# Memory products, queries, cross attention and its projection put in one woven order; memory keys turned instead of projected twice

## What was changed

There is now one list of units, `cross_plan`, and TensorE, ScalarE and VectorE go through it in the same order. Memory tiles stand between query tiles; the remaining query tiles and the first 24 projection tiles stand between scores and values of the heads. The transposed projection of the prompt's keys is left out: the keys made for the output are copied to bf16 and turned on TensorE (`kraw`). Values and sums have one set of banks (4, 5, 6) instead of two, scores have banks 2 and 3, and there are four tiles for the exponentials instead of three. The squares for the second feed-forward's first two norms have places of their own, and their second block has its own rates (`rsf`). The four weight blocks of the memory products have a semaphore each. The loads of the output weights, of the cached keys and values and of the feed-forward's first weights hang on other events. Two buffers of the earlier attention stage (`nt`, `od`) are moved, and a wait on `d_sout` falls away there. Behind the loads the diff shows new lines alone; what they take the place of (`pe_mem`, `pe_cross`, `act_cross`, `dve_cross`, `pe_mem_cached` and their like) stands in the kernel above. The functions `pe_query` and `dve_cross_out` hold the same instructions as the loops that they come from.

```diff
-    OWN = {("f", 1, 0), ("f", 1, 1), ("m", 1024), ("m", 1536), ("m", 2048), ("c", 1536)}
+    OWN = {("f", 1, 0), ("f", 1, 1), ("m", 1024), ("m", 1536), ("m", 2048), ("c", 1536), ("f", 2, 0), ("f", 2, 1)}
 
     def norm_sq(self, key, kc):
 
 
+        if key == ("c", 1536):
+            return self.q(kc, 1536, 2048)
         if key[0] == "f" and key in self.OWN:
-            return self.sq8[key[2]][kc]
-        if key == ("c", 1536):
-            return self.sqc[kc]
+            return self.sq8[key[2]][kc] if key[1] == 1 else self.q(kc, 512 * key[2], 512 * key[2] + 512)
         if key in self.OWN:
             return self.sqm[kc + 8 * (key[1] == 1536)] if key[1] < 2048 else self.sql[:, 128 * kc:128 * kc + 128]
         return self.sq[kc % 2]
 
     def norm_rs(self, key):
-        return self.rsm if key == ("m", 1536) else self.rsx if key == ("mem", 0) else self.rs
+        return self.rsm if key == ("m", 1536) else self.rsf if key == ("f", 2, 1) else self.rsx if key == ("mem", 0) else self.rs
...
-            G["c_pv"].wait_ge(e, 47)
+            G["c_pv"].wait_ge(e, 23)
...
-        if f == 2:
-            for (b, c0, c1) in self.ffn_blocks(0):
-                G["p_res"].wait_ge(e, (3, 7, b))
-                self.act_norm(e, ("f", f, b), lambda kc: self.h(kc, c0, c1), c1 - c0)
...
+    def pe_proj_tile(self, e, which, n):
+        G = self.G
+        tiles = self.proj_tiles(which)
+        oc, bi = tiles[n]
+        half, o = oc // 4, oc % 4
+        c0, c1 = TB[bi]
+        turns = 3 if which == 2 else 2
+        if n >= turns:
+            G["p_res"].wait_ge(e, (which,) + tiles[n - turns])
+        for kc in range(KC):
+            lhs, slot = self.proj_w(which, kc, half, o)
+            G[slot].wait_ge(e, ("p", which))
+            m = e.matmul(self.proj_bank(which, n)[:, 0:c1 - c0], lhsT=lhs, rhs=self.proj_src(which, kc, c0, c1), start=kc == 0, stop=kc == KC - 1)
+        m.then_inc(G["p_mm"].sem, G["p_mm"].up((which, oc, bi)))
 
     def proj_bank(self, which, n):
-        banks = self.proj_banks(which)
-        return self.ps[banks[n % len(banks)]]
-
-    def proj_banks(self, which):
-        return (4, 5) if which == 3 else (6, 0, 1)
+        if which == 2:
+            return self.ps[(6, 0, 1)[n % 3]]
+        return self.ps[(5 if n >= 24 else 0) + n % 2]
...
-        else:
-            G["d_sout"].wait_ge(e, 5)
...
+        for i, n in enumerate(self.MEM):
...
+    MEM = [6, 7, 4, 5, 0, 2, 1, 3]
+
+    def mem_last(self, slot):
+        return self.MEM[6 + slot]
...
-        for c in (2, 3, 0, 1):
-            if c == 2:
+        for c in (3, 2, 0, 1):
+            if c == 3:
                 G["n_xn"].wait_ge(e, ("mem", 0))
...
-        G["c_tmm"].wait_ge(e, 3)
+        wv = self.W["w_co"].rearrange("(k p) n -> p k n", p=128)
+        for half in range(2):
+            G["c_tmm"].wait_ge(e, 3 if half else 5)
+            if half:
+                for s in range(2):
+                    g = G["d_mv%d" % (s + 1)]
+                    e.dma_start(out=self.mvt[1 + s][:, :].rearrange("p (t c) -> p t c", c=1024), in_=self.cmv[s].rearrange("(t p) c -> p t c", p=128)
+                                ).then_inc(g.sem, g.up(0))
+            g = G["d_cw%d" % half]
+            e.dma_start(out=self.cwo[half][:, :].rearrange("p (k n) -> p k n", n=512),
+                        in_=wv[:, :, half * 512:(half + 1) * 512]).then_inc(g.sem, g.up(("p", 3)))
+        G["q_mm"].wait_ge(e, (7, 3))
         for s in range(2):
             e.dma_start(out=self.ckraw[s][:, :].rearrange("p (t c) -> p t c", c=1024), in_=self.cmk[s].rearrange("(t p) c -> p t c", p=128)
                         ).then_inc(G["d_ckraw"].sem, G["d_ckraw"].up(s))
-        for s in range(2):
-            g = G["d_mv%d" % (s + 1)]
-            e.dma_start(out=self.mvt[1 + s][:, :].rearrange("p (t c) -> p t c", c=1024), in_=self.cmv[s].rearrange("(t p) c -> p t c", p=128)
-                        ).then_inc(g.sem, g.up(0))
-        G["c_tmm"].wait_ge(e, 7)
-        wv = self.W["w_co"].rearrange("(k p) n -> p k n", p=128)
-        for half in range(2):
-            g = G["d_cw%d" % half]
-            e.dma_start(out=self.cwo[half][:, :].rearrange("p (k n) -> p k n", n=512),
-                        in_=wv[:, :, half * 512:(half + 1) * 512]).then_inc(g.sem, g.up(("p", 3)))
...
+    def pe_mem_tile(self, e, n):
+        G = self.G
+        i, c, tt = self.MEM.index(n), n // 2, n % 2
+        tv = self.mem_w(c)[:, :].rearrange("p (k n) -> p k n", n=512)
+        G["d_mw%d" % c].wait_ge(e, c)
         G["n_xn"].wait_ge(e, ("mem", 0))
...
+        if i >= 2:
+            G["c_tput"].wait_ge(e, self.MEM[i - 2])
+        for kc in range(KC):
+            m = e.matmul(self.ps[2 + i % 2][:, :], lhsT=self.mn[:, kc * 256 + tt * 128:kc * 256 + (tt + 1) * 128],
+                         rhs=tv[:, kc, :], start=kc == 0, stop=kc == KC - 1)
+        m.then_inc(G["c_tmm"].sem, G["c_tmm"].up(n))
+
+    def act_mem_tile(self, e, n):
+        G = self.G
+        i = self.MEM.index(n)
+        G["c_tmm"].wait_ge(e, n)
+        if i >= 2:
+            G["d_mo%d" % (i % 2)].wait_ge(e, self.MEM[i - 2])
+            G["c_mcast"].wait_ge(e, self.MEM[i - 2])
+        e.activation(out=self.mstg[i % 2][:, :], in_=self.ps[2 + i % 2][:, :], func=AF.Copy
+                     ).then_inc(G["c_tput"].sem, G["c_tput"].up(n))
+
+    def dve_mem_tile(self, e, n):
+        G = self.G
+        i, half, tt = self.MEM.index(n), n // 2 % 2, n % 2
+        G["c_tput"].wait_ge(e, n)
+        if n >= 4:
+            G["c_tmm"].wait_ge(e, 7)
+            dst = self.mvt[0][:, tt * 1024 + half * 512:tt * 1024 + (half + 1) * 512]
+        else:
+            if tt == 1:
+                G["c_ktr"].wait_ge(e, 0)
+            dst = self.kraw[:, half * 512:(half + 1) * 512]
+        e.tensor_copy(out=dst, in_=self.mstg[i % 2][:, :]).then_inc(G["c_mcast"].sem, G["c_mcast"].up(n))
+
+    def pe_mem_keys(self, e, i):
+
+        G = self.G
+        ms, tt = i // 2, i % 2
+        if ms:
+            G["d_ckraw"].wait_ge(e, 1)
+        else:
+            G["c_mcast"].wait_ge(e, 2 + tt)
+        if i:
+            G["c_kput"].wait_ge(e, i - 1)
+        else:
+            G["n_ln"].wait_ge(e, ("c", 1536))
+        src, o = (self.ckraw[ms - 1], tt * 1024) if ms else (self.kraw, 0)
+        ptv = self.ps[7][:, :].bitcast(BF16)
+        for kc in range(KC):
+            t = e.transpose(ptv[:, kc * 128:(kc + 1) * 128], src[:, o + kc * 128:o + (kc + 1) * 128], self.idb[:, :])
+        t.then_inc(G["c_ktr"].sem, G["c_ktr"].up(i))
+
+    def dve_mem_keys(self, e, i):
+        G = self.G
+        ms, tt = i // 2, i % 2
+        G["c_ktr"].wait_ge(e, i)
+        e.tensor_copy(out=self.raw(self.mkT[ms], 0, 128, tt * 128, [[256, 8], [1, 128]]),
+                      in_=self.ps[7][:, :].bitcast(BF16).rearrange("p (k t) -> p k t", t=128)
+                      ).then_inc(G["c_kput"].sem, G["c_kput"].up(i))
...
+    def cross_plan(self):
+
+
+        plan = [("query", n) for n in range(8)]
+        for i in range(8):
+            plan.append(("query", 8 + i))
+            if i % 2:
+                plan.append(("mem", self.MEM[i // 2]))
+        plan.append(("norm", 0))
+        behind = {0: ("mem", 0), 1: ("mem", 2), 3: ("keys", 0), 4: ("mem", 1), 5: ("mem", 3), 7: ("keys", 1)}
+        for i in range(8):
+            plan.append(("query", 16 + i))
+            if i in behind:
+                plan.append(behind[i])
+        for it in range(16):
+            kind, n = ("query", 24 + 2 * it) if it < 8 else ("proj", 2 * it - 16)
+            plan += [("scores", it), (kind, n)]
+            if it:
+                plan.append(("values", it - 1))
+            if it in (12, 13):
+                plan.append(("keys", 2 * it - 22))
+            plan.append((kind, n + 1))
+            if it in (12, 13):
+                plan.append(("keys", 2 * it - 21))
+        for it in range(16, 24):
+            plan += [("scores", it), ("proj", it), ("values", it - 1)]
+        plan.append(("values", 23))
+        return plan + [("proj", n) for n in range(24, 40)]
+
+    def cross_set(self, it):
+        ms, c0, c1 = self.QSETS[it // 4]
+        return ms, it % 4, c0, c1, c1 - c0
...
+    def pe_cross_scores(self, e, it):
+        G = self.G
+        ms, hh, c0, c1, w = self.cross_set(it)
+        kT = self.mkT[ms][:, :].rearrange("p (k t) -> p k t", t=256)
+        tiles = [n for n, (oc, bi) in enumerate(self.query_tiles()) if TB[bi][0] <= c0 < TB[bi][1]]
+        for on_act in range(2):
+            done = [n for n in tiles if self.query_on_act(n) == bool(on_act)]
+            if done:
+                G["q_put_act" if on_act else "q_put_dve"].wait_ge(e, done[-1])
+        G["c_kput"].wait_ge(e, 2 * ms + 1)
+        if it == 0:
+            G["c_tput"].wait_ge(e, 3)
+        for kt in range(2):
+            if it:
+                G["c_ex"].wait_ge(e, (it - 1, kt))
+            for dc in range(2):
```

(166 more changed lines are left out.)

311 lines of the change are left out of this document (58 added, 253 removed).

## The computation

```python
def mem_kv(mem, g_mem, w_ck, w_cv):
    bsz = mem.shape[0]
    m = rmsnorm(mem, g_mem)
    mk = (m @ w_ck).reshape(bsz, N_MEM, N_MEM_HEADS, MEM_HEAD_DIM)
    mv = (m @ w_cv).reshape(bsz, N_MEM, N_MEM_HEADS, MEM_HEAD_DIM)
    return mk, mv

def cross_attend(h, g_cross, w_cq, w_co, mk, mv):
    bsz, L, _ = h.shape
    q = (rmsnorm(h, g_cross) @ w_cq).reshape(bsz, L, N_MEM_HEADS, MEM_HEAD_DIM)
    s = jnp.einsum('bqhd,bkhd->bhqk', q.astype(F32), mk.astype(F32)) * (MEM_HEAD_DIM ** -0.5)
    p = jax.nn.softmax(s, axis=-1)
    o = jnp.einsum('bhqk,bkhd->bqhd', p, mv.astype(F32)).reshape(bsz, L, D_MODEL)
    return o.astype(h.dtype) @ w_co
...
        hp = hp + merge_groups(yp_ssm, yp_att, w_out[l])
        mkp, mvp = mem_kv(mem_prompt, g_mem[l], w_ck[l], w_cv[l])
        hp = hp + cross_attend(hp, g_cross[l], w_cq[l], w_co[l], mkp, mvp)
        xp = ffn_half(hp, g_ffn2[l], w_ffn2_gu[l], w_ffn2_d[l])
...
        hs = hs + cross_attend(hs, g_cross[l], w_cq[l], w_co[l], cache_mem_k[l], cache_mem_v[l])
```

## Where the time went without the edit

| what | value |
|---|---|
| time, median of 3 | 1946.01 us |
| profiled execution, its own time | 1938.58 us |
| its span (slowest core, core 3) | 1937.0 us |
| spans of the 8 cores | 1916.2 to 1937.0 us |
| TensorE matmuls, busy | 1778.7 us (92%), 11676 |
| VectorE, ScalarE busy | 749.8 us (39%), 639.1 us (33%) |
| chain that ended last | TensorE 75%, ScalarE 7%, VectorE 6% |
| query tiles (L2827), busy | 59.8 us, 320 matmuls |
| cross projection (L1914) from 1335.97 us on | until 1409.25 us, the sums of squares among them |

### One profiled run, no edit

The page is one execution under the profiler, slowest core; times in us unless marked ns, Lnnn a source line. Parts: engine busy times, 40 slices in busy tenths (PEclk is TensorE's granted clock), DMA queues, the critical chain, the costliest instruction groups (busy, mean ns, idle before and its releaser), DMA issues.

```text
span 1937.0 us, 31845 instructions; the slowest of 8 cores (1916.2 to 1937.0 us)
## 1 busy us (share of the span) xinstructions
PE 1778.7 (92%) x11676; PEld 910.6 (47%) x11676; DVE 749.8 (39%) x1658; ACT 639.1 (33%) x1165; POOL 207.6 (11%) x291
## 2 busy tenths in 40 slices
PE   6899999999999898798888889877999999999997
PEld 3354444554354463365655534423344444555555
DVE  3222132342328978343676353133522222222233
ACT  4222211211222232487878433153211121111222
POOL 1112000110018012010110000000011200011000
PEclk9999999999999988599998999988999999999999
DMA  7677805553028433764875322153048870355222
GB/s 167 100 116 99 113 1 125 71 67 45 0 29 214 57 102 107 140 85 83 137 115 121 67 44 44 30 101 44 1 55 98 104 103 1 44 66 66 44 87 88
DMA packets 189283, 153.98 MB, mean 79 GB/s; under 512 B 15762, under 2 KB 173580, under 8 KB 188092
## 3 DMA queue, kind: packets, MB, share of 16 engines
q0 software_dynamic: 152896, 91.93, 36.1%
q1 hardware_dynamic: 36236, 60.01, 10.3%
HBM read 209.57 MB, written 33.51 MB: 125 GB/s over the span
## 4 chain that ended last, share of the span: by engine, by line
PE 75%; ACT 7%; DVE 6%; issue 4%; DMA 3%; POOL 2%; SPq 1%; ACTq 0%; DVEq 0%; POOLq 0%
PE pp L742 17%; PE pp L713 16%; PE pp L706 16%; PE pp L1914 6%; PE pp L2356 3%; PE pp L2827 3%; PE pp L2295 2%; ACT sq L572 2%; ACT P L2426 2%; PE pp L884 2%; PE pp L600 2%; POOL s5et L1357 1%; DVE s5yt L1798 1%; POOL s5E L1357 1%; PE pp L1017 1%
## 5 line engine op out<-in xcount | busy, mean ns | idle before, releaser
L706 PE MATMUL pp<-xn,wg 128*128 128x512 bf16 (+1 forms) x1760 | 363.8, 348 | 6.2 <-DVE xn L608 3.8
L713 PE MATMUL pp<-xn,wu 128*128 128x512 bf16 (+1 forms) x1760 | 361.7, 348 | 2.8 <-DMA wu<-w_ffn_gu 2.8
L742 PE MATMUL pp<-h,wd 128*128 128x512 bf16 (+1 forms) x1760 | 334.9, 352 | 5.8 <-DVE h L811 3.8
L811 DVE TENSOR_TENSOR h<-pp,sg 128x512 bf16<-128x512 f32 (+1 forms) x220 | 134.7, 612 | 487.2 <-PE pp L713 458.8
L767 ACT ACTIVATE sg<-pp 128x512 bf16<-128x512 f32 (+1 forms) x220 | 117.2, 533 | 492.4 <-PE pp L706 488.6
L706 PEld LDWEIGHTS pp<-xn,wg 128*128 128x128 bf16 x1760 | 159.3, 98 | 174.3 <-issue 13.4
L742 PEld LDWEIGHTS pp<-h,wd 128*128 128x128 bf16 x1760 | 158.9, 99 | 174.6 <-issue 17.0
L713 PEld LDWEIGHTS pp<-xn,wu 128*128 128x128 bf16 x1760 | 159.7, 98 | 170.5 <-issue 6.1
L2426 ACT ACTIVATE P<-pp,kb 128x768 bf16<-128x768 f32 (+2 forms) x204 | 162.1, 828 | 42.0 <-PE pp L2295 19.4
L830 DVE SCALAR_TENSOR_TENSOR hT<-pp,hT 128x512 f32<-128x512 f32 (+1 forms) x80 | 48.5, 610 | 241.3 <-PE pp L742 241.3
L665 POOL DMA_DIRECT2D wg<-w_ffn_gu x44 | 39.1, 888 | 871.0 <-PE pp L713 786.1
(11 more groups left out here) (333 smaller groups left out, 1847.0 us busy)
## 6 DMA issues: line engine op xcount, KB each, us to landing
wg<-w_ffn_gu POOLq DMA_DIRECT2D x44, 512.0 KB, 6.5
wu<-w_ffn_gu POOLq DMA_DIRECT2D x44, 512.0 KB, 8.5
hT<-hsc SPq DMA_DIRECT2D x8, 1088.0 KB, 7.4
xstg<-xp SPq DMA_DIRECT2D x16, 512.0 KB, 6.2
ktok<-ck POOLq DMA_DIRECT2D x16, 512.0 KB, 7.5
vtc<-cv POOLq DMA_DIRECT2D x16, 512.0 KB, 6.0
yp<-yst SPq DMA_DIRECT2D x16, 512.0 KB, 2.6
wd<-w_ffn_d POOLq DMA_DIRECT2D x22, 256.0 KB, 10.9
```

Source lines behind the costliest of these rows:

```text
L706: m = e.matmul(pg[:, 0:w], lhsT=gv[:, kc, j * 128:(j + 1) * 128], rhs=self.fm(self.xn, kc, c0 - s0, c1 - s0, nc_), start=kc == 0, stop=kc ...
L713: m = e.matmul(pu[:, 0:w], lhsT=uv[:, kc, j * 128:(j + 1) * 128], rhs=self.fm(self.xn, kc, c0 - s0, c1 - s0, nc_), start=kc == 0, stop=kc ...
L742: m = e.matmul(pt[:, 0:w], lhsT=wv[:, hc, o * 128:(o + 1) * 128], rhs=self.fm(self.h1, hc, c0 - s0, c1 - s0, nc_), start=hc == 0, stop=hc ...
L811: e.tensor_tensor(out=self.fm(self.h1, hc, c0 - s0, c1 - s0, s1 - s0), in0=self.ps[2 * r + 1][:, 0:w], in1=self.sg[r][:, 0:w], op=ALU.mult ...
```

## Measured

New time over old: 0.9734, so faster.

The kernel now takes 1890.41 us (median of 6 runs, 1887.68 to 1894.55), beside 1944.55 us for the kernel before (median of 6, 1938.49 to 2184.41). The ratio is 0.9734, 95% interval 0.9713 to 0.9755, so some 52 us less.

What follows compares the result with a forecast made beforehand. The prediction took TensorE, 92% busy, to set the end. Removed work, waits, idle time and low clock sum to 48 us, less 2 us for one set of sum banks: 46 us, so 1900 us, range 1884 to 1918 us.

Steps and rivals of the forecast that it cites:

- the 46 us of the sum: Memory products, cross attention, output projection and second feed-forward's sums: gains of 48 us less 2 us given back leave 46 us.
- TensorE bounds the stretch: From memory products to output projection TensorE waits for ScalarE and VectorE; time gained there moves the rest one for one.
- Without the second projection of the keys: Transposed key products, 8.3 us busy and 4.1 us waiting, give way to 16 turns: net about 10 us.
- No wait for the last staging copy at the first scores, and no low clock after it: Start of cross attention: 8.2 us of waiting gone, and 3 us less as the next 6.06 us run near full clock.
- waits between the value tiles: Smaller waits at the value tiles and at the start of the projection, about 4 us together, go away.
- Query and projection tiles fill the idle time of the heads: Tiles fill TensorE's idle 9.3 us in wide heads and 7.9 us in narrow ones; near full clock saves 2 us more.
- One set of banks instead of two costs 2 us: Cross attention gives back 2 us: wide heads are covered, narrow heads and first scores behind turned keys may stall.
- Squares for the second feed-forward's norms made earlier: Sums of squares ahead of the second feed-forward lose their 3.5 us wait for ScalarE, their squares being made earlier.
- The strongest way to the other side: All 24 units stall, clock stays 0.50, some 100 us double, kernel about 2000 us; slower by over 2%: chance 0.03.

## Review

### Why the prediction was right in size and wrong in one reason

The main cause of the gain is that TensorE, the engine that sets the end, no longer waits or does double work between the first query tile and the second feed-forward: that stretch went from 234.7 to 193.1 us, 41.6 us less; a wait for a store in the attention stage, no longer needed, was worth another 9 to 10 us. The time went from 1944.55 to 1890.41 us, ratio 0.9734 (0.9713 to 0.9755), so some 52 us less; 1900 us was forecast, 1884 to 1918 us as the range. Two misses went opposite ways: the stretch gave 4 us less than the 46 us of the sum, and the store's wait, which was not in it, gave more.

- **TensorE bounds the stretch, and what it gains there reaches the end.** Right. The rest behind the stretch takes 527.5 us in both kernels.
- **Without the second projection of the keys, about 10 us.** Right: with it put back alone, the stretch is 9.8 us longer and the kernel has 0.9798 of before's time. The 16 turns that replace it were put at no more than 3.2 us, which makes 9.2 us; they take 0.9 us, and the first scores wait 1.0 us for their copy.
- **No wait for the last staging copy at the first scores, and no low clock after it, 11 us; waits between the value tiles, some 2 of the 4 us for small ones.** Right in mechanism, some 2 us too high. The first scores now wait 1.0 us and run at a granted clock of 1.00, where they waited 8.2 us and ran at 0.50, the level of 1.2 GHz. With the memory tiles in a row again, the stretch is 10.4 us longer, through other waits of the same staging. The 8.2 us are those of the core with the longest stretch; over the eight cores that wait went from 5.3 to 8.2 us, 6.5 us on the mean, which is most of what was too high. One of the small waits is still there: 1.5 us for the last divisions at the start of the projection, now 1.6 us. The Trainium skill, "TensorE: Matmul & The Clock Gate", section "Part 1: The HAM clock gate", says that this clock falls when the array has been idle and comes back under work; the trace agrees, with 0.50 right behind the 8.2 us.
- **Query and projection tiles fill the idle time of the heads, 9.3 us in the wide ones and 7.9 us in the narrow ones.** The step that failed, in its reason. The idle time went, but in the wide heads the tiles were hardly needed for it. With all heads in a row again, no tile between them and two sets of banks, a wide head takes 2.28 us, against 2.91 us before and 2.16 us of its own work in the new kernel. The stretch is 9.0 us longer in that run, and about 5 us of it, by an estimate from its rows, come from turning the cached keys four in a row; about 4 us are left for the tiles. What emptied the wide heads is a part of the change that the prediction passed over: the new order goes by whole heads, both halves' scores and then both halves' values of the head before. With the old halves put back on top of the row, a wide head is at 2.91 us again, and the stretch another 10.8 us longer. With only half a head between scores and values, ScalarE stands 0.61 us for the sums of the second half, then makes their logarithm and exponential, 0.60 and 0.63 us, and the exponential that TensorE waits for stands behind them; with a whole head between them it is ready. So the order is enough by itself. No run keeps the tiles and puts the halves back, so whether the tiles would have been enough too is not shown, and the 10.8 and 4 us hold for taking the tiles out first.
- **One set of banks instead of two costs 2 us, at the narrow heads and perhaps at the first scores.** Too low, and seen in the right places: the narrow heads wait 3.6 us for the divisions, the first tile behind them 1.6 us. The wide heads, with two tiles of 1.73 us between, don't wait. The first scores wait 1.0 us for their turned keys, as was said; the 2.9 us between the turns of the cached keys were not foreseen. What one set would cost without tiles between was not tried.
- **Squares for the second feed-forward's norms made earlier, 3.5 us.** Right in mechanism, too low. Before, the two groups of sums stood for 4.64 and 4.48 us between projection tiles, now 1.73 us each, 5.7 us less; the forecast counted their waits alone. No run puts this back alone, but in one with five other things undone together (store wait, memory row, key projection, heads in a row, halves) all projection tiles stand in a row as before, and that part takes 66.3 us against 71.5 us, 5.2 us less on the mean of the cores. The whole stretch of that run is 230.0 us against 234.7 us before; its other parts differ too, by 5.5 us less and 6.1 us more, so that the two totals lie close is in part chance.
- **What the sum left out.** The change moves a buffer of the attention stage (`nt1`) and drops a wait that guarded its old place. VectorE had stood 10.3 us there on the store of the state outputs, TensorE 9.1 us on VectorE. With the wait put back alone the queries begin 10.0 us later, and the kernel has 0.9782 of before's time. The sum of 46 us was meant for the stretch alone, which gave 41.6 us on the mean of the cores; its rows came from the core with the longest stretch (238.5 us, the mean is 234.7), and on that core the gain was 44.8 us. The store's wait brought 9.1 us more. Without it the time would still have been inside the range: 0.9782 of the kernel before's 1943 us is 1901 us.
- **The strongest way to the other side, every unit waiting and the clock at 0.50.** It did not happen: the granted clock is 1.00 among the wide heads and 0.97 among the narrow ones, and the divisions hold up TensorE three times, 3.6 us in all, and once more at the first tile behind.

Two sentences of the Trainium skill, "Perfetto Trace Analysis", bear on the failed step. In "Optimization Strategy" it holds that where the busiest engine changes from regime to regime, interleaving them may help "in addition to optimizing within each regime"; here the second, the order of scores and values within the heads, was worth 10.8 us with the heads in a row, and the first, by the estimate above, about 4 us. In the same section it says that the same gap repeating on the engine that should be saturated can mean that there isn't enough SBUF or PSUM; here the repeating gap of 0.55 us was the order of the work, since it came back with the halves while banks and buffers stayed the same.

### What to carry to other kernels

Where an engine waits with the same short gap in every turn, look first at the order in the queue of the engine it waits for: what it needs may stand behind work that nobody waits for yet, and one more turn of distance may remove the gap without any filling, as it did here. Then weave in independent work for what is left, and space products whose outputs leave through a few staging places. Look at what a run puts in besides what it takes out: keys turned in a row made the missing tiles look twice as dear. When a change moves buffers, read in the trace every wait that the old place had: one dropped line was worth 10 us here.

### What the runs showed of the hardware

ScalarE's instructions overlap in the records when nothing holds them. An exponential of 128x512 alone takes 0.59 us in the records, two back to back 1.07 us, and a wide head's four instructions (two exponentials, the logarithm and the exponential of the sums, 0.60 and 0.63 us) repeat every 2.28 us on the mean, under the sum of their four durations, 2.41 us. Added durations make that engine look slower than it is.

The start of the stretch differs from core to core within one execution (1150.0 to 1166.5 us in the new kernel), while its length there agrees within 1 us. Before, the length too went from 233.3 to 238.5 us. A term of a few us is better read from the length of a stretch on all cores than from the time or the rows of the slowest one.

The granted clock fell where a few short matmuls stood between waits. In the run with the heads in a row it was 0.69 over the 8.5 us in which the cached keys were turned, 0.50 at the scores behind them, and 1.00 among the wide heads ahead of them, where TensorE was busy 28.38 of 28.85 us.
